# The prompts' complex product in three operations of 2048 columns, its late modulation blocks in other places, and the two roles' programs exchanged

## The edit

`Kspec` gets a third plane per order and half: ScalarE writes the imaginary part, the real part and the negated imaginary part. The product of a half is then one operation of 2048 columns for the real part and one for the imaginary part, each with both planes of X, and one sum of 2048 columns that writes both parts. The first product waits for both copies of X. `FFT_P` names the rides (R) as steps of their own: one ahead of the first F, none between the first order's last I and the second order's first F, and the last one ahead of the last I. The wait for the last convolution tile goes from TensorE to ScalarE; TensorE waits for the turned tiles alone. The descriptor scratch area becomes 8192 bytes per partition, and the latents' program stands in the If, the prompts' in the Else; which core runs which role stays.

```diff
--- before.py
+++ after.py
@@ -117,7 +117,7 @@
 
 def write_program(known):
 
-    nc = bass.Bass("TRN2", target_bir_lowering=False)
+    nc = bass.Bass("TRN2", target_bir_lowering=False, dynamic_dma_scratch_size=8192)
     tables = []
 
     def din(name, shape, dt=F32):
@@ -181,7 +181,7 @@
         REG_BYTES = 58 * 1024
         region = sb("region", [128, REG_BYTES // 2], BF16)
         ring = [sb(f"ring{i}", [128, 2048], BF16) for i in range(3)]
-        spec = sb("spec", [128, 16, 256], BF16)
+        spec = sb("spec", [128, 24, 256], BF16)
         gate_bc = sb("gate_bc", [128, D], F32)
         ident_b = sb("ident_b", [128, 128], BF16)
         ident_f = sb("ident_f", [128, 128], F32)
@@ -295,7 +295,7 @@
                     return [(0, 256, wide[:, 0:2048].rearrange("p (a b) -> p a b", a=8)),
                             (256, 256, RV(36992, [8, 256], BF16)), (512, 512, HT(g, l)[:, :, 512:1024])]
                 return [(0, 512, wide.rearrange("p (a b) -> p a b", a=8)),
-                        (512, 512, spec.rearrange("p (a two) b -> p a (two b)", two=2))]
+                        (512, 512, spec[:, 0:16, :].rearrange("p (a two) b -> p a (two b)", two=2))]
 
             def folded(g, l, j):
 
@@ -350,7 +350,7 @@
 
             HY = {g: Hy(g) for g in groups}
             if role == "prompts":
-                Kspec = spec.rearrange("p (o r c) d -> p o r (c d)", o=2, r=4)
+                Kspec = spec.rearrange("p (o j r c) d -> p o j r (c d)", o=2, j=2, r=3)
                 wins = RV(24576, [3, 512], F32)
                 delta = RV(30720, [512], F32)
                 f1, f2 = RV(16384, [512], F32), RV(22528, [512], F32)
@@ -361,8 +361,8 @@
                 skip_r = ybuf[0:1, 4:6, :].rearrange("p a b -> p (a b)").bitcast(F32)
                 taps = [(fa, fb), [ybuf[:, 6 + i, :].rearrange("p (a b) -> p a b", a=2) for i in range(2)]]
                 Yp = RV(24576, [4, 4 * 512], BF16).rearrange("p r (s c) -> p r s c", s=4)
-                Xp = [[RV(40960 + b * 4096 + c * 2048, [2, 512], BF16) for c in range(2)] for b in range(2)]
-                prod = [RV(49152 + i * 2048, [2, 512], BF16) for i in range(4)]
+                Xp = [RV(40960 + b * 4096, [2, 2, 512], BF16) for b in range(2)]
+                prod = RV(49152, [8, 512], BF16).rearrange("p (q c s) n -> p q c s n", q=2, c=2)
             else:
                 Ks = spare.bitcast(BF16).rearrange("p (j o m r) -> p j o m r", j=4, o=2, m=2)
                 fab = [RV(16384, [2, 8, 512], BF16),
@@ -383,7 +383,8 @@
                 TURNS = [("F", 0, 0), ("F", 0, 1), ("I", 0, 0), ("F", 0, 2), ("I", 0, 1), ("F", 0, 3), ("I", 0, 2), ("I", 0, 3),
                          ("I", 1, 0), ("I", 1, 1), ("I", 1, 2), ("I", 1, 3)]
 
-            FFT_P = [("F", 0, 0), ("F", 0, 1), ("I", 0, 0), ("I", 0, 1), ("F", 1, 0), ("F", 1, 1), ("I", 1, 0), ("I", 1, 1)]
+            FFT_P = [("R", 0, 0), ("F", 0, 0), ("R", 1, 0), ("F", 0, 1), ("R", 2, 0), ("R", 3, 0), ("I", 0, 0), ("R", 4, 0),
+                     ("I", 0, 1), ("F", 1, 0), ("R", 5, 0), ("F", 1, 1), ("R", 6, 0), ("I", 1, 0), ("R", 7, 0), ("I", 1, 1)]
 
 
             OFF_Q, OFF_SG0, OFF_K0, OFF_V0 = 0, 8192, 16384, 28672
@@ -967,12 +968,13 @@
                         if n == 3:
                             marks.note(("wuse", fill), "proj_pe")
 
-                    pe.wait_ge("conv_dve", (g, "gg", 15, 1))
-                    pe.wait_ge("ld_inv", "all")
-                    for step, (what, o, sp) in enumerate(FFT_P):
-                        if step:
-                            ride(8 * groups.index(g) + step - 1)
+                    for what, o, sp in FFT_P:
+                        if what == "R":
+                            ride(8 * groups.index(g) + o)
+                            continue
                         if what == "F":
+                            if o == 0:
+                                pe.wait_ge("conv_dve", (g, "turned", 7))
                             if o == 1:
                                 pe.wait_ge("fft_dve", (g, "inv", 0, sp, 1))
                             for j in range(2):
@@ -989,6 +991,7 @@
                                     bank_of["x", g, o, sp, j, c] = b
                                     bank_free[b] = bank_free[b + 1] = [("fft_act", (g, "x", o, sp, j, c))]
                             continue
+                        pe.wait_ge("ld_inv", "all")
                         pe.wait_ge("fft_dve", (g, "Y", o, sp, 1))
                         for i in range(2):
                             b = pairs.next()
@@ -1009,7 +1012,6 @@
                             mm.then_inc(*done("fft_pe", (g, "inv", o, sp, i)))
                             bank_of["inv", g, o, sp, i] = b
                             bank_free[b] = bank_free[b + 1] = [("fft_dve", (g, "inv", o, sp, i))]
-                    ride(8 * groups.index(g) + 7)
                     marks.note(((g, 0, "fft"), "pe"), "fft_pe")
 
                 def rows(a, part, c2, tb, wb, b):
@@ -1593,7 +1595,11 @@
                 def spectrum(o):
                     for r in range(4):
                         act.wait_ge("filt_pe", ("k", o, r))
-                        ac.copy(Kspec[:, o, r, :], pb[4 + r]).then_inc(*done("filt_act", ("k", o, r)))
+                        j, c = divmod(r, 2)
+                        ac.copy(Kspec[:, o, j, 1 - c, :], pb[4 + r]).then_inc(*done("filt_act", ("k", o, r)))
+                        if c == 1:
+                            ac.activation(Kspec[:, o, j, 2, :], pb[4 + r], AF.Identity, scale=-1.0).then_inc(
+                                *done("filt_act", ("k", o, r)))
 
                 def late_mod(j):
                     l, blk = LATE_MOD[j]
@@ -1808,24 +1814,23 @@
                 def fft_p(g):
                     before = {}
                     n = 0
-                    for step, (what, o, sp) in enumerate(FFT_P):
-                        if step:
-                            late_mod(8 * groups.index(g) + step - 1)
-                            first_q(g, step - 1)
-                        if what == "I":
+                    for what, o, sp in FFT_P:
+                        if what == "R":
+                            late_mod(8 * groups.index(g) + o)
+                            first_q(g, o)
+                        if what != "F":
                             continue
+                        act.wait_ge("conv_dve", (g, "gg", 15, 1))
                         for j in range(2):
                             if n >= 2:
                                 act.wait_ge("fft_dve", before[n - 2])
                             for c in range(2):
                                 act.wait_ge("fft_pe", (g, "x", o, sp, j, c))
                                 b = bank_of["x", g, o, sp, j, c]
-                                ac.copy(Xp[n % 2][c], pball[:, b * 512:(b + 2) * 512].rearrange(
+                                ac.copy(Xp[n % 2][:, c], pball[:, b * 512:(b + 2) * 512].rearrange(
                                     "p (s c) -> p s c", s=2)).then_inc(*done("fft_act", (g, "x", o, sp, j, c)))
                             before[n] = (g, "prod", o, sp, j)
                             n += 1
-                    late_mod(8 * groups.index(g) + 7)
-                    first_q(g, 7)
                     marks.note(((g, 0, "fft"), "act"), "fft_act")
 
                 def proj(g, l):
@@ -2271,23 +2276,24 @@
                     dve.wait_noted(((g, 0, "conv"), "dve"))
                     n = 0
                     last = None
-                    for step, (what, o, sp) in enumerate(FFT_P):
+                    for what, o, sp in FFT_P:
+                        if what == "R":
+                            continue
                         two = slice(2 * sp, 2 * sp + 2)
                         if what == "F":
                             for j in range(2):
-                                Xc, Xs = Xp[n % 2]
-                                Kc, Ks = [Kspec[:, o, 2 * j + c, :].unsqueeze(1).to_broadcast([128, 2, 512])
-                                          for c in range(2)]
+                                X = Xp[n % 2]
                                 n += 1
                                 if last is not None:
                                     dve.wait_ge("fft_dve", last)
-                                for p, x, kk, c in zip(prod, (Xc, Xc, Xs, Xs), (Kc, Ks, Ks, Kc), (0, 0, 1, 1)):
-                                    dve.wait_ge("fft_act", (g, "x", o, sp, j, c))
-                                    ve.tensor_tensor(p, x, kk, ALU.mult).then_inc(*done("fft_dve", (g, "prod", o, sp, j)))
+                                dve.wait_ge("fft_act", (g, "x", o, sp, j, 1))
+                                for q in range(2):
+                                    by = Kspec[:, o, j, 1 - q:3 - q, :].unsqueeze(2).to_broadcast([128, 2, 2, 512])
+                                    ve.tensor_tensor(prod[:, q], X, by, ALU.mult).then_inc(
```

(12 more changed lines are left out.)

## What the kernel has to compute

```python
def bidir_long_conv(z, k_fwd, k_bwd, skip):
    length = z.shape[1]
    kc = jnp.concatenate([k_fwd, jnp.zeros_like(k_fwd[:1]), k_bwd[:0:-1]], axis=0)
    z32 = z.astype(jnp.float32)
    spec = jnp.fft.rfft(z32, n=2 * length, axis=1) * jnp.fft.rfft(kc, axis=0)[None]
    y = jnp.fft.irfft(spec, n=2 * length, axis=1)[:, :length]
    return (y + z32 * skip.astype(jnp.float32)).astype(z.dtype)

def even_mixer(h, ...):
    hy_u, hy_g, q, k, v, df_g = jnp.split(h @ w_in, EV_SPLITS, axis=-1)
    u = short_conv(hy_u, conv_w, conv_b)
    z, g1, g2 = jnp.split(u, 3, axis=-1)
    for o, g in enumerate((g1, g2)):
        z = g * bidir_long_conv(z, filt[:, o, 0], filt[:, o, 1], skip[o])
    y_a = z * jax.nn.silu(hy_g)
    ...   # differential attention on q, k, v gives y_b
    return jnp.concatenate([y_a, y_b], axis=-1) @ w_out, (new_k, new_v)

def reference(...):
    for layer in range(DEPTH):          # 2: even_mixer, then odd_mixer (GQA)
        hp, gate_p = adaln_in(xp, norm_g[layer], cond_ctx @ w_mod[layer] + b_mod[layer])
        hs, gate_s = adaln_in(xs, norm_g[layer], cond_lat @ w_mod[layer] + b_mod[layer])
        ...
        xp = xp + gate_p * out_p
        xs = xs + gate_s * out_s
    return (rms_norm(xp, final_g), rms_norm(xs, final_g), new_diff_k, new_diff_v, new_gqa_k, new_gqa_v)
```

## Where the time went without the edit

| | us |
|---|---|
| median of 3 executions | 791.99 (789.32 to 792.47) |
| profiled execution, its own time | 790.2 |
| its span on the slowest core (core 1, prompts) | 788.8 |
| spans of the prompt cores | 788.8, 788.4, 786.3, 783.9 |
| spans of the latent cores | 744.8, 743.8, 746.2, 748.5 |
| core 1: TensorE busy | 685.3 (87%) |
| core 1: VectorE busy | 473.2 (60%) |
| core 1: ScalarE busy | 440.4 (56%) |

### Its profile

The page is one execution under the profiler, slowest core; times in us unless marked ns, Lnnn a source line. Parts: engine busy times, 40 slices in busy tenths (PEclk is TensorE's granted clock), DMA queues, the critical chain, the costliest instruction groups (busy, mean ns, idle before and its releaser), DMA issues.

```text
span 788.8 us, 14606 instructions; the slowest of 8 cores (743.8 to 788.8 us)
## 1 busy us (share of the span) xinstructions
PE 685.3 (87%) x4852; PEld 396.8 (50%) x4852; DVE 473.2 (60%) x894; ACT 440.4 (56%) x932; POOL 113.7 (14%) x108
## 2 busy tenths in 40 slices
PE   2289999999959989999898869989998999898993
PEld 0144444467736654444576646634644654563551
DVE  4844767775448857757843378834634673561584
ACT  2625588423367855553433569579536548844552
POOL 2000100010033400100100225110006410000000
PEclk9999999999978999999999979999999999999998
DMA  7994763469580025615666440048622004474022
GB/s 227 190 180 113 207 113 51 82 104 184 141 135 5 2 39 93 114 29 86 125 116 152 111 78 1 1 74 177 149 60 54 1 2 84 88 186 181 13 96 110
DMA packets 36571, 77.98 MB, mean 99 GB/s; under 512 B 3753, under 2 KB 21835, under 8 KB 36236
## 3 DMA queue, kind: packets, MB, share of 16 engines
q0 software_dynamic: 16448, 45.88, 35.0%
q1 hardware_dynamic: 20044, 31.10, 11.3%
HBM read 101.87 MB, written 20.97 MB: 156 GB/s over the span
## 4 chain that ended last, share of the span: by engine, by line
PE 58%; DVE 15%; ACT 12%; issue 7%; DMA 5%; DVEq 0%; SPq 0%; ACTq 0%; POOLq 0%
PE pball L1019 13%; PE pball L1244 12%; PE pball L887 10%; PE pball L1110 8%; DVE sb_region L2286 4%; PE pball L1200 3%; ACT sb_region L1843 3%; ACT sb_region L1846 2%; DVE sb_region L2289 2%; PE pball L1142 2%; PE pball L719 2%; ACT sb_region L1880 2%; DMA sb_wbuf<-ev_w_in 2%; DMA sb_hT<-ev_w_out 1%; PE pball L1151 1%
## 5 line engine op out<-in xcount | busy, mean ns | idle before, releaser
L1924 ACT ACTIVATE sb_region<-pball 128x1024 bf16<-128x1024 f32 x64 | 63.5, 1018 | 37.1 <-PE pball L1142 36.9
L1019 PE MATMUL pball<-sb_region,sb_wbuf 128*128 128x512 bf16 x320 | 75.1, 385 | 2.9 <-DMA sb_wbuf<-ev_w_in 2.9
L1019 PE MATMUL pball<-sb_hT,sb_wbuf 128*128 128x512 bf16 x320 | 73.6, 379 | 2.9 <-DMA sb_wbuf<-ev_w_in 1.5
L2199 DVE SCALAR_TENSOR_TENSOR sb_region<-sb_region,sb_vA 128x1024 f32<-128x1024 f32 x24 | 30.8, 1284 | 35.1 <-ACT sb_region L1774 35.1
L1019 PEld LDWEIGHTS pball<-sb_region,sb_wbuf 128*128 128x128 bf16 x320 | 30.8, 99 | 37.7 <-issue 4.4
L1019 PEld LDWEIGHTS pball<-sb_hT,sb_wbuf 128*128 128x128 bf16 x320 | 30.4, 98 | 37.4 <-issue 3.9
L1244 PE MATMUL pball<-sb_wide,sb_ybuf 128*128 128x256 bf16 (+1 forms) x256 | 47.7, 331 | 1.2 <-DVE sb_ybuf L2609 0.9
L1718 ACT ACTIVATE sb_ring<-sb_x 128x1024 bf16<-128x1024 f32 (+1 forms) x32 | 33.2, 1039 | 27.1 <-DVE sb_x L2653 22.0
L2286 DVE TENSOR_TENSOR sb_region<-sb_region,sb_spec 128x1024 bf16<-128x1024 bf16 x64 | 39.9, 685 | 12.8 <-ACT sb_region L1823 10.4
L1865 ACT ACTIVATE sb_region<-pball 128x512 bf16<-128x512 f32 x40 | 23.2, 598 | 37.0 <-PE pball L1019 36.9
L1200 PE MATMUL pball<-sb_region 128*128 128x130 bf16 x512 | 38.9, 233 | 5.2 <-DVE sb_ring L2579 3.7
(11 more groups left out here) (219 smaller groups left out, 1469.4 us busy)
## 6 DMA issues: line engine op xcount, KB each, us to landing
sb_wbuf<-ev_w_in POOLq DMA_DIRECT2D x20, 512.0 KB, 7.0
sb_x<-xp SPq DMA_DIRECT2D x16, 512.0 KB, 5.3
y_p<-sb_x SPq DMA_DIRECT2D x16, 512.0 KB, 3.6
sb_wbuf<-od_w_in POOLq DMA_DIRECT2D x14, 512.0 KB, 6.9
sb_ring<-ev_w_in POOLq DMA_DIRECT2D x12, 512.0 KB, 7.6
sb_x<-w_mod_first POOLq DMA_DIRECT2D x4, 1024.0 KB, 24.2
sb_modw<-w_mod_late POOLq DMA_DIRECT2D x8, 512.0 KB, 6.3
sb_ring<-w_mod_late POOLq DMA_DIRECT2D x8, 512.0 KB, 6.1
```

What stands on the lines that cost most here:

```text
L1019: mm = te.matmul(pb[b], wb[:, kc, c2 * 128:(c2 + 1) * 128], HT(*a.tag)[:, kc, tb * 512:(tb + 1) * 512], start=(kc == 0), stop=(kc == 7))
L1924: ac.activation(E[i % 8], pball[:, b * 512:(b + 2) * 512], AF.Exp, scale=a.scale).then_inc(*done("att_act", (a.tag, "E", i)))
L2199: ve.scalar_tensor_tensor(hy.U, rw[:, :, 0:hy.seglen], vA[:, 88 + cc:89 + cc], hy.U, ALU.mult, ALU.add).then_inc(*done("conv_dve", (g, "U1 ...
```

## Expected

Prompt cores set the time, with TensorE busy but waiting for VectorE at turns of the spectrum stages. Savings of 8.6 us over two groups, plus 0.8 for clock, less 1.5 for copies, net 7.9: 784 us, range 778 to 789.5.

## Timing with the edit

Run time went down by 1.1%.

| | before | after |
|---|---|---|
| median | 792.47 us (789.32 to 794.91) | 783.91 us |
| ratio to the kernel before | | 0.9887 (0.9849 to 0.9926) |
| profiled execution, its own time | 790.2 us | 785.46 us |
| span of core 1 in it | 788.8 us | 783.9 us |
| spans of the other prompt cores | 788.4, 786.3, 783.9 | 782.0, 777.3, 777.0 |

The kernel became 8.6 us faster (1.1%). One of the five executions after the change, of 887.85 us, ran with one die's cores at a granted clock of 0.80 to 0.82; here and in the experiments the medians count such executions and the ratios leave them out.

The account below looks back on a forecast made before the run.

Parts of the forecast that it names:

- The ride behind the last inverse step: End of each group's spectrum stage: a 2.13 us ride moved ahead of that step into a wait; minus 2.1 us a group.
- The ride ahead of the second order's first transform: Mid-stage: removing this ride leaves about 1.2 of 2.1 us, as its product now waits for both ScalarE copies.
- The ride in front, with the second copy: Stage start: one ride precedes the first transform and the product waits for the second ScalarE copy; plus 1.5 us a group.
- The three long operations: VectorE's eight units per group: 3.75 us each instead of 4.06, 0.31 less, so 2.5 us a group.
- The sum: Spectrum stage, per group: 2.5 + 2.1 + 1.2 - 1.5 = 4.3 us saved, together 8.6 us.
- The clock in Q: Q's last inverse step: 5.32 us against P's 3.65 at a lower clock; part of that 1.7 may go, say 0.8.
- The copies of the filter's spectrum: Ahead of the projection: four negated copies of 0.60 us, two of them on the chain; about 1.5 us cost.
- The exchange of the programs: The two roles' places in memory: priced at nothing; with slower weight issues, the strongest risk, over 12 us, about 796 us.

## Review

### Why the prediction was right in time, and which of its terms were mis-sized

**The main cause.** A prompt core takes two groups, P and Q, through a spectrum stage each. The rides (a late modulation block and a q tile, 2.13 us of TensorE each) no longer stand where TensorE is the engine that everybody waits for. With this new order alone (its moved waits included, the products and the programs' places left as they were) the mean span of the prompt cores fell from 786.9 to 779.5 us; with the whole change it was 779.3 us. With the long products alone it was 786.6 us, with the exchange of the programs alone 786.2 us. The forecast was 784 us (778 to 789.5), the measured median 783.91 us.

P's stage on core 1, cut at the end of the convolution projection and at the starts of the first order's last inverse step, the second order's last inverse step and the first key projection:

| kernel | to the first order's last inverse | from there to the second order's last inverse | from there to the key projection |
|---|---|---|---|
| before | 20.5 us | 24.3 us | 6.0 us |
| long products alone | 20.3 us | 24.4 us | 6.0 us |
| new order alone | 21.1 us | 22.1 us | 3.9 us |
| whole change | 21.3 us | 22.2 us | 3.9 us |
| every ride one step earlier | 20.9 us | 26.0 us (24.3 without 1.69 us lost to a lower clock) | 3.9 us |

**The ride behind the last inverse step: right.** Forecast minus 2.1 us a group. The last segment went from 6.0 to 3.9 us in every kernel that has this ride ahead of the step. It goes into time in which TensorE waits for the last products, which alone set when the step starts. The wait is still 1.74 us with the new order (1.75 before), since the ride that went from the middle left the same segment: three rides lie in it instead of four. With the last ride moved and the middle one left, five rides lie in it, and it grew by 0.9 us (26.9 us, of which 1.7 is clock, against 24.3).

**The ride ahead of the second order's first transform: right.** Forecast minus 1.2 us a group: 2.1 for the ride, less 0.9 for the second ScalarE copy that the product waits for there. With the order alone, where the product does not wait for that copy, the segment fell by the whole ride (24.3 to 22.1 us). With every ride moved but this one, the segment kept its 24.3. The chain runs from the inverse step through the next transform and ScalarE's copy to the products, and what TensorE does in between is paid in full. With the long products alone the segment grew by 0.1 us though its four units were 0.8 us shorter, so the second copy costs 0.9 us.

**The ride in front, with the second copy: about right.** Forecast plus 1.5 us a group. With the order alone the first order's last inverse step starts 0.6 us later (21.1 against 20.5 us). In the whole change it starts 0.9 us later though four units in front of it are 0.8 us shorter, which makes 1.7.

**The three long operations: the step that was mis-sized.** Forecast minus 2.5 us a group, from eight units of 3.75 us. Each unit takes 3.86 us where it took 4.06, so it shrank by 0.20 us, not by 0.31, and the eight give 1.6 us. The long product was estimated well (1.16 us, measured 1.18); a pair of 1024-column products took 1.25 us (half of 2.50) and the long sum takes 1.23 against 1.29 for two, so joining two operations saves under 0.1 us. The rest of the miss is in the sum and the waits: they take 1.50 us of the unit (3.86 - 2.36), where the forecast's figures leave 1.43. The Trainium skill, VectorE: DVE Perf Modes, in the section on the TRN2 errata, says that each SBUF-source operation pays a fixed cost beside the one per column; the trace agrees in kind, with about 0.07 us for a product and 0.06 for a sum as all that a joining gets back. Against the saving stands the second copy that the first product of a half waits for, 0.8 to 0.9 us in each order. The two cancel: alone, the products changed the time by a ratio of 0.9982 (0.9948 to 1.0016), and the two waits of TensorE for VectorE stayed about as long (1.89 and 1.84 us against 1.88 and 1.75). The smaller descriptor area was not run by itself; it is part of this kernel and of the whole change with the prompts' program first, and no cost shows in either.

**The sum.** Forecast 4.3 us a group. Measured in P's stage on core 1 3.3 us with the whole change, which is 1.6 (units) + 2.1 + 1.2 - 1.7 up to rounding; most of the miss, 0.9 us a group, is the units'. With the order alone it was 3.6 us (2.1 + 2.1 - 0.6).

**The clock in Q: right that it may go, its cause not shown.** In the kernel before, Q's last inverse step ran in 5.32 us on three of the four prompt cores (granted clock 0.68 on core 1) and in 3.65 on the fourth (granted clock 1.00), each time after the same idle time of 2.10 us. After the change it took 3.65 us on all four, after 1.84 to 1.88 us idle. But with the order alone it took 3.65 us after 2.10 us idle, and with every ride one step earlier 5.32 us on three cores after 2.11. The length of the wait alone does not decide it. In the profiled executions it was worth about 1.25 us on average (three quarters of 1.67), where the forecast had 0.8.

**The copies of the filter's spectrum: over-priced.** Forecast plus 1.5 us, with two of the four negated copies on the chain ahead of the projection. One of them stands on it and adds 0.4 us: from the start of the first copies to the projection it is now 2.18 us (68.23 to 70.41) against 1.80 (64.03 to 65.83).

**Luck in the total.** The units were over-priced by 1.8 us over both groups, the copies by 1.1 us, and the clock under-priced by 0.45 us; these errors nearly cancel, and so 7.9 us were forecast where the mean of the prompt cores fell by 7.6. That the median came within 0.1 us of 784 is chance: the interval of the ratio (0.9849 to 0.9926) is 6 us wide.

**The exchange of the programs: priced at nothing, and nothing it was, but not for want of an effect.** The prompt program starts 4.3 us later (first filter matmul at 12.5 us instead of 8.2, its first load issue takes 3.45 us instead of 0.40) and ends 4.6 us sooner behind its last VectorE operation (3.4 us instead of 8.0). With the exchange undone in the changed kernel the mean of the prompt cores was 779.6 us against 779.3. The Trainium skill, Runtime: NRT & Kernel Launch, in the section on instruction fetch mechanics, says that a taken branch to code outside the current pages must wait for a load of that code. The traces agree in where the time goes, at the program's start for the role that stands second and at its end for the role that stands first, which has to jump over the other's program; that the wait is a load of code was only argued, as no row names it.

**What stays open.** Between P's stage and Q's the changed kernel took 172.0 to 172.3 us on its four prompt cores and the one before 174.0 to 174.1, while the kernel with the order alone took 171.1 to 175.8. With the programs exchanged alone it was 170.7 to 173.0 us, and with the whole change but the prompts' program first 173.4 to 176.7: the shorter stretch goes more with the program's place than with the order. On core 1 two idle times of TensorE in that stretch are shorter after the change, one ahead of a tile of P's projections (1.48 to 0.51 us) and one ahead of the transposes of P's attention output (5.60 to 4.15 us). Why they are was not tried.

### What to carry to other kernels

Filler work that keeps TensorE busy belongs in front of the steps that wait for another engine, and must not stand between a step and the transform that feeds that engine: here, moving two such pieces of 2.13 us out of the chain gave 2.1 us each, at 0.6 us for the piece that had to go in front. Such moves depend on one another: the last piece moved alone made the segment ahead of it 0.9 us longer, since the middle piece still stood there. Joining operations shortened a pipelined unit only by the fixed part of each (here 0.20 of 4.06 us), and cost the overlap of its first half with the copy that feeds it. In a program with a branch for each role, look at both ends before a late start is called a loss.

### What the runs showed of the hardware that was not expected

- A role's program pays once for its place beside the other's, wherever it stands: in second place 4.3 us at its start, in first place 4.6 us at its end (core 1). The latents' program shows the same at its end: 7.4 us behind its last VectorE operation in first place, 3.0 in second (core 0, the programs exchanged alone and the kernel before).
- A stretch at the lower of TensorE's two clock levels (1.2 instead of 2.4 GHz) costs 1.7 us per step here (5.30 against 3.61 us, 5.32 against 3.65, at a mean granted clock of 0.68 against 1.00). It came on all four prompt cores at one step of P where the idle time ahead was 2.60 us, on one of four where it was 2.06 to 2.22 us, and never at that step in the new order, which has next to no idle time there. At the last step of Q, idle times of 2.10 and 2.11 us went with and without it.
- Behind the spectrum stages, cores with the same program differ by up to 5.6 us in one execution (390.5 against 384.9 us after Q's stage), with granted clocks of 0.96 and 0.98.
